# Expert weights in one DMA per expert, another order at the end, and the low halves of the split on VectorE

## What was changed

- The host lays the weights of an expert out as one row of 48 KB per partition (gate-and-up part 0, part 1, down) in one array. The units of an expert lie side by side in the ring; the first 24 MB are loaded in the same order of units as before, so the units that expert 0 uses are now 9, 10, 11.
- Group 1 is refilled in units as before. Groups 2 to 6 are loaded whole: one DMA of 6 MB per expert, after both halves of the down product that used its place, with one semaphore for the expert.
- In group 7 the refills are in units; gate and up of its third and fourth expert come before the down weights of both, and only the fourth's down unit, the last load, is in 1 MB halves. TensorE does gate and up of the fourth before down of the third, and fills a wait with four idle products (`turn_over`); there are two buffers for the turned hidden values.
- In groups 0 to 6 the scatter comes after both halves of the down product.
- The output leaves in two DMAs of 512 KB, one issued by SyncE and one by ScalarE.
- The low parts 6, 8, 10 and 12 of the split are made by VectorE, in its order, and no longer by GpSimd.

```diff
-EXPERT_UNITS = [(11, 7, 8), (10, 6, 9), (1, 2, 0), (3, 4, 5)]
+EXPERT_UNITS = [(9, 10, 11), (6, 7, 8), (0, 1, 2), (3, 4, 5)]
...
-POOL_LO = (6, 8, 10, 12)
...
-    gate_up = np.asarray(inputs["w_gate_up"])[0].reshape(EXPERTS, 2, CT, P, 2 * FF).transpose(0, 1, 3, 2, 4)
+    gate_up = np.asarray(inputs["w_gate_up"])[0].reshape(EXPERTS, 2, CT, P, 2 * FF).transpose(0, 3, 1, 2, 4)
     down = np.asarray(inputs["w_down"])[0].reshape(EXPERTS, CT, P, 2, 512).transpose(0, 2, 3, 1, 4)
-    return {"in_w_gate_up": np.ascontiguousarray(gate_up).reshape(EXPERTS, 2, P, UNIT),
-            "in_w_down": np.ascontiguousarray(down).reshape(EXPERTS, P, UNIT)}
+    return np.concatenate([gate_up.reshape(EXPERTS, P, 2 * UNIT), down.reshape(EXPERTS, P, UNIT)], axis=2)
...
+            def load_whole(e, j):
+
+                u = EXPERT_UNITS[j][0]
+                sp.dma_start(ring[:, u * UNIT:(u + 3) * UNIT], w_expert[e]).then_inc(whole_loaded[j], 16)
...
+            def refill_gate_up(g, j, by_sides):
+
+                for part in range(2):
+                    sp.wait_ge(gu_used, 4 * BATCH * g + (4 * (j - BATCH) + 2 * part + 2))
+                    if by_sides and part:
+                        load_expert(BATCH * g + j, j, part)
+                    else:
+                        load_part(BATCH * g + j, j, part)
+
+            def refill_down(g, j, by_sides):
+
+                sp.wait_ge(y_done, 2 * BATCH * g + (2 * (j - BATCH) + 2))
+                if by_sides:
+                    load_expert(BATCH * g + j, j, 2)
+                else:
+                    load_part(BATCH * g + j, j, 2)
+
             def refill(g, last):
 
+                for j in range(BATCH - 2 if last else BATCH):
+                    refill_gate_up(g, j, False)
+                    refill_down(g, j, False)
+                if last:
+                    refill_gate_up(g, BATCH - 2, False)
+                    refill_gate_up(g, BATCH - 1, False)
+                    refill_down(g, BATCH - 2, False)
+                    refill_down(g, BATCH - 1, True)
+
+            refill(1, False)
+            with sp.Fori(2, BATCHES - 1) as g:
                 for j in range(BATCH):
-                    for part in range(2):
-                        sp.wait_ge(gu_used, 4 * BATCH * g + (4 * (j - BATCH) + 2 * part + 2))
-                        if last and j == BATCH - 1 and part:
-                            load_expert(BATCH * g + j, j, part)
-                        else:
-                            load_part(BATCH * g + j, j, part)
-                    if last and j == BATCH - 1:
-                        for side in range(2):
-                            sp.wait_ge(y_done, 2 * BATCH * g + (2 * (j - BATCH) + side + 1))
-                            load_expert(BATCH * g + j, j, 2, (side,))
-                    else:
-                        sp.wait_ge(y_done, 2 * BATCH * g + (2 * (j - BATCH) + 2))
-                        load_part(BATCH * g + j, j, 2)
-
-            with sp.Fori(1, BATCHES - 1) as g:
-                refill(g, False)
+                    sp.wait_ge(y_done, 2 * BATCH * g + (2 * (j - BATCH) + 2))
+                    load_whole(BATCH * g + j, j)
             refill(BATCHES - 1, True)
...
-            for h in range(NH):
-                for cb, done in enumerate((final_act, final_dve)):
-                    sp.wait_ge(done, h + 1)
-                    sp.dma_start(out_d[:, h, 512 * cb:512 * cb + 512], fin[:, h, 512 * cb:512 * cb + 512]
-                                 ).then_inc(stored, 16)
-            sp.wait_ge(stored, 2 * 16 * NH)
+                    sp.dma_start(ring[:, 0:3 * UNIT], w_expert[e]).then_inc(ov_loaded, 16)
+            sp.wait_ge(final_act, 1)
+            sp.wait_ge(final_dve, 1)
+            sp.dma_start(out_d[:, 0], fin[:, 0]).then_inc(stored, 16)
+            sp.wait_ge(stored, 16 * NH)
...
+            def await_unit(g, j, part, passes):
+
+                u = EXPERT_UNITS[j][part]
+                if passes is None:
+                    if part == 0:
+                        pe.wait_ge(whole_loaded[j], 16 * g - 16)
+                else:
+                    if passes == 0:
+                        pe.wait_ge(loaded[u][0], 16)
+                    pe.wait_ge(loaded[u][1], 16 * passes + 16)
...
+            group(0, 0)
+            group(1, 1)
+            with pe.Fori(2, BATCHES - 1) as g:
+                group(g, None)
+
+            g = BATCHES - 1
+            begin_group(g)
+            expert(g, 0, 2)
+            expert(g, 1, 2)
+            gate_up(g, 2, 2)
+            await_y(2 * (EXPERTS - 2))
+            turn_hidden(g, 2)
+            gate_up(g, 3, 2)
+            pe.wait_ge(hidT_ready, EXPERTS - 1)
+            turn_hidden(g, 3)
+            turn_over(4)
+            pe.wait_ge(hidT_ready, EXPERTS)
+            down_whole(g, 2, 2)
+            u = EXPERT_UNITS[3][2]
+            pe.wait_ge(loaded[u][0], 32)
+            await_y(2 * (EXPERTS - 1) - 1)
+            down(g, 3, 0)
+            scatter(g, 0, (0,))
+            pe.wait_ge(loaded[u][1], 48)
+            down(g, 3, 1)
+            scatter(g, 0, (1,))
+            scatter(g, 1, range(NH))
...
+            act.wait_ge(final_act, 2)
+            act.wait_ge(final_dve, 2)
+            nc.scalar.dma_start(out_d[:, 1], fin[:, 1]).then_inc(stored, 16)
...
-            pool.wait_ge(conv_done, 1)
-            split_lo(6)
-            split_lo(8)
-            split_lo(10)
-
...
             turned_lo("Tm", ms_, "norm_mem")
+            split_lo(6)
             split_lo(7)
...
             link(V.scalar_tensor_tensor(gate_i, gate_i, 1.0, xc, ALU.add, ALU.mult))
+            split_lo(8)
             split_lo(9)
...
                 plain(f"Tqk{c}", qkT[:, 2 * c:2 * c + 2])
+            split_lo(10)
             split_lo(11)
...
             V.tensor_reduce(soft[:, 8:16], p1, AX.X, ALU.max, negate=True).then_inc(smax, 1)
+            split_lo(12)
             split_lo(13)
```

More of the change, by code:

```diff
@@ L200, with block_kernel @@
 READS_IN_A = list(_reads)
-def block_kernel(nc, x, mem, dense, w_gate_up, w_down, norm_final, early, late, out):
+def block_kernel(nc, x, mem, dense, w_expert, norm_final, early, late, out):
     with ExitStack() as ctx:
@@ L225, in block_kernel @@
         small = sb("small", [P, 9 * P])
+        more_hidT = sb("more_hidT", [P, P])
         take, gtake = (small[:, a:a + NH * P].rearrange("p (h e s) -> p h e s", h=NH, e=BATCH) for a in (0, 2 * P))
@@ L229, in block_kernel @@
         give = small[:, 4 * P:6 * P]
-        th, hid, hidT = (small[:, a:a + P] for a in (6 * P, 7 * P, 8 * P))
+        th, hid = (small[:, a:a + P] for a in (6 * P, 7 * P))
+        hidTs = (small[:, 8 * P:9 * P], more_hidT)
         rankm_more = sb("rankm", [P, NH, EXPERTS + BATCH])
@@ L339, in block_kernel @@
         loaded = [[sem(f"loaded{u}_{side}") for side in range(2)] for u in range(UNITS)]
+        whole_loaded = [sem(f"whole_loaded{j}") for j in range(BATCH)]
         filled = [sem(f"filled{b}") for b in range(BANKS)]
@@ L342, in block_kernel @@
         raw_loaded = [sem(f"raw_loaded{r}") for r in range(RAW)]
-        w_hi, w_lo, w_lo_pool = sem("w_hi"), sem("w_lo"), sem("w_lo_pool")
+        w_hi, w_lo = sem("w_hi"), sem("w_lo")
         w_lo_first = sem("w_lo_first")
@@ L423, in await_split @@
         def await_split(eng, m):
[L425 to L428, removed]
+            eng.wait_ge(w_lo, m + 1)
         def await_half_used(eng, m):
@@ L445, in load_expert, with load_unit @@
                     n = slice(HALF * side, HALF * side + HALF)
-                    src = (w_gate_up[e, part] if part < 2 else w_down[e])[:, n]
-                    sp.dma_start(unit(u)[:, n], src).then_inc(loaded[u][side], 16)
+                    sp.dma_start(unit(u)[:, n], w_expert[e][:, UNIT * part:UNIT * part + UNIT][:, n]
+                                 ).then_inc(loaded[u][side], 16)
             def load_part(e, j, part):
                 u = EXPERT_UNITS[j][part]
-                src = w_gate_up[e, part] if part < 2 else w_down[e]
-                sp.dma_start(unit(u), src).then_inc(loaded[u][1], 16)
+                sp.dma_start(unit(u), w_expert[e][:, UNIT * part:UNIT * part + UNIT]).then_inc(loaded[u][1], 16)
+            def load_unit(u, sides=range(2)):
+                j = [u in units for units in EXPERT_UNITS].index(True)
+                load_expert(j, j, EXPERT_UNITS[j].index(u), sides)
+            def load_whole(e, j):
+                u = EXPERT_UNITS[j][0]
+                sp.dma_start(ring[:, u * UNIT:(u + 3) * UNIT], w_expert[e]).then_inc(whole_loaded[j], 16)
             def load_half(m):
@@ L472, in _ @@
                 if m == UNIT_11_AT:
-                    load_expert(0, 0, 0)
+                    load_unit(11)
                 if m == MIXER_DONE_AT:
                     await_fill(sp, "out7")
-                    load_expert(0, 0, 1)
-                    load_expert(0, 0, 2)
+                    load_unit(7)
+                    load_unit(8)
                 load_half(m)
```

(235 more changed lines are left out.)

## The computation

```python
h = h + hybrid_mixer(rms_norm(h, norm_mix), w_in, ...)
h = h + memory_cross_attention(rms_norm(h, norm_cross), mem, norm_mem, w_xq, w_xkv, w_xo)
h = h + hier_moe(rms_norm(h, norm_ffn), ...)
return rms_norm(h, norm_final)

def hier_moe(xn, ...):                       # 32 experts, D 1024, FF 512
    # grp: best of 4 groups; top_i: 2 best of its 8 experts; gates: their weights
    def expert_block(args):
        e, xb = args
        gate, up = jnp.split(xb @ w_gate_up[e], 2, axis=-1)
        return (jax.nn.silu(gate) * up) @ w_down[e]
```

## The kernel as it stood

| | |
|---|---|
| median of 3 runs | 668.65 us |
| profiled execution | 666.09 us |
| its span | 664.3 us |
| PE busy | 515.4 us (78%) |
| DVE busy | 236.3 us (36%) |
| ACT busy | 181.3 us (27%) |
| POOL busy | 42.0 us (6%) |
| DMA | 237.93 MB, mean 358 GB/s |
| chain that ended last | PE 44%, DMA 38%, SPq 11% |

### One profiled run, no edit

How to read it: one execution, slowest core, us unless ns; L and a number is a source line. 1 busy time by engine, 2 the same in 40 slices (tenths; PEclk the granted TensorE clock), 3 DMA queues, 4 the chain that set the end, 5 groups by cost and what they waited for, 6 DMA issues and landing times.

```text
span 664.3 us, 13610 instructions
## 1 busy us (share of the span) xinstructions
PE 515.4 (78%) x5794; PEld 381.9 (57%) x5794; DVE 236.3 (36%) x518; ACT 181.3 (27%) x399; POOL 42.0 (6%) x25
## 2 busy tenths in 40 slices
PE   3999999999999887888756846865585576558654
PEld 3988998789888655555433533533363344335432
DVE  3796987664654632222210311211021112112113
ACT  6559557264442112021110100011011001010103
POOL 2033431200000000000000000000000000000000
PEclk9999999999999999899977987988799779779879
DMA  8754834396578799999999999999999999999993
GB/s 357 283 199 177 318 135 178 131 403 230 190 279 356 296 374 428 431 427 427 427 427 431 427 431 427 428 427 427 430 428 431 428 427 427 427 431 429 427 419 148
DMA packets 21899, 237.93 MB, mean 358 GB/s; under 512 B 2417, under 2 KB 2545, under 8 KB 3953
## 3 DMA queue, kind: packets, MB, share of 16 engines
q1 hardware_dynamic: 21872, 237.55, 86.5%
HBM read 236.49 MB, written 1.05 MB: 358 GB/s over the span
## 4 chain that ended last, share of the span: by engine, by line
PE 44%; DMA 38%; SPq 11%; DVE 3%; ACT 1%; issue 1%; POOL 1%; ACTq 0%; DVEq 0%
DMA ring<-in_w_gate_up 29%; PE psum L593 15%; SPq L453 11%; PE psum L579 10%; DMA ring<-in_w_down 8%; PE psum L865 6%; PE psum L894 3%; PE psum L839 2%; PE psum L827 2%; DMA landing<-in_dense 1%; PE psum L750 1%; PE psum L727 1%; PE psum L562 1%; SPq L447 1%; PE psum L771 1%
## 5 line engine op out<-in xcount | busy, mean ns | idle before, releaser
L865 PE MATMUL psum<-ring,xg 128*32 128x256 f32 x2048 | 139.6, 420 | 66.0 <-DMA ring<-in_w_gate_up 59.7
L865 PEld LDWEIGHTS psum<-ring,xg 128*32 128x32 f32 x2048 | 73.5, 118 | 119.1 <-issue 82.5
L593 PE MATMUL psum<-split_w,split_act 128*128 128x512 f32 x432 | 101.9, 393 | 1.2 <-DVE res L1458 1.2
L894 PE MATMUL psum<-ring,small 128*32 128x128 f32 x2048 | 80.7, 319 | 23.7 <-DMA ring<-in_w_down 16.0
L593 PEld LDWEIGHTS psum<-split_w,split_act 128*128 128x128 f32 x432 | 80.3, 188 | 18.5 <-DVE res L1458 1.6
L894 PEld LDWEIGHTS psum<-ring,small 128*32 128x32 f32 x2048 | 67.6, 128 | 40.3 <-issue 26.8
L1691 DVE COPY ybuf<-psum 32x128 f32<-32x128 f32 x128 | 37.2, 291 | 121.9 <-PE psum L894 121.1
L1155 ACT ACTIVATE small<-psum 128x128 f32<-128x128 f32 x32 | 8.9, 277 | 239.7 <-PE psum L865 239.7
L579 PE MATMUL psum<-split_act,split_w 128*128 128x256 f32 x576 | 70.1, 284 | 0.9 <-DVE split_act L1287 0.9
L956 ACT ACTIVATE split_w<-landing 128x2048 fp32r<-128x2048 f32 x30 | 57.3, 1914 | 49.2 <-PE psum L593 26.0
L1274 DVE TENSOR_TENSOR split_w<-landing,split_w 128x2048 fp32r<-128x2048 f32 x25 | 60.3, 2413 | 29.3 <-ACT split_w L956 29.3
(11 more groups left out here) (178 smaller groups left out, 342.5 us busy)
## 6 DMA issues: line engine op xcount, KB each, us to landing
ring<-in_w_gate_up SPq DMA_DIRECT2D x55, 2048.0 KB, 49.3
ring<-in_w_down SPq DMA_DIRECT2D x27, 2048.0 KB, 49.4
landing<-in_dense SPq DMA_DIRECT2D x30, 1024.0 KB, 5.7
ring<-in_w_gate_up SPq DMA_DIRECT2D x18, 1024.0 KB, 7.5
ring<-in_w_down SPq DMA_DIRECT2D x10, 1024.0 KB, 11.8
res<-in_x SPq DMA_DIRECT2D x2, 512.0 KB, 3.6
work<-in_mem SPq DMA_DIRECT2D x1, 1024.0 KB, 11.3
out<-ring SPq DMA_DIRECT2D x4, 256.0 KB, 2.4
```

The costliest lines, as they stand in the source:

```text
L593: i = mm(b, src[t][:, k0 + k, P * h:P * h + P], w[a][:, k, :], start=first and k == 0 and n == 0, stop=last and k == CT - 1 and n == 2)
L865: i = mm(half[SLOTS * strip:SLOTS * strip + SLOTS], xg[:, CT * part + k, SLOTS * j:SLOTS * j + SLOTS], w[:, k, :, P * strip:P * strip + P] ...
L894: i = mm(bank((HY, GATHER)[side])[SLOTS * strip:SLOTS * strip + SLOTS, 0:P], hidT[:, SLOTS * k:SLOTS * k + SLOTS], w[:, side, k, P * strip ...
```

## On the chip

The kernel needs nearly the same time, 0.49% less.

| | before | after |
|---|---|---|
| median of 20 runs | 668.88 us (665.46 to 671.40) | 665.87 us (663.62 to 669.05, and one of 853.08) |
| ratio | 1 | 0.9951, 95% interval 0.9935 to 0.9967 |
| profiled execution | 666.09 us | 664.22 us |
| its span | 664.3 us | 662.4 us |

The kernel is 0.5% faster, 3.0 us between the medians. The run of 853.08 us had a granted clock of 0.557 where the others had 0.91 to 0.94, and is left out of the ratio. The profiled execution of before was one of its faster ones, so this pair of traces holds 1.9 us of the difference.

The account below looks back on a forecast made before the run. The stream of expert weights was taken to set the pace, DMA engines always busy at 429 GB/s from 350 to 450 us. Sum: 668.65 - 4 - 2.5 - 0.5 = 661.7 us, said as 662; range 657 to 667.5 us.

Parts of the forecast that it names:

- Rate of the stream: Expert-weight loads of groups 2 to 6: 48 KB rows save a fixed 0.02 us per row; up to 6.6 us, counted 4 us.
- The end: Last down product: with down weights loaded last, its second half follows their landing instead of starting at 653.97 us; 2.5 us less.
- The output: Output issues at the kernel's end: two instead of four, which take 1.81 us; about 0.5 us less.
- The early stage: Four splits moved to VectorE, 9.1 us: part given back beside GpSimd's splits, PE runs ahead; no gain, no loss.
- The rival: Early splits delay PE and the stream's start by 9 us, long rows bring nothing: about 675 us; slower given 0.10.

## Looking back

### Why the prediction was right in direction and wrong in size

A time of 662 us was forecast, 6.7 us less; measured were 665.87 us, 3.0 us less by the medians. That lies in the stated range of 657 to 667.5 us, but the forecast's sum counted 7.0 us of gain: 2.1 us too much at the end, 1.2 in the rate of the stream and 0.5 in the output. The main cause of the measured gain is the length of the rows that the DMA engines read and write: with the same 6 MB DMAs cut from rows of 48 KB into rows of 16 KB the kernel took 668.49 us, 1.0002 of before, and with rows of 8 KB 672.13 us.

- **Rate of the stream (4 us were counted): right in mechanism, somewhat too large.** It was read as a fixed cost per row, 0.02 us, from a window of 10 us at the end of the kernel before, where rows of 8 KB came at 415 GB/s. The rows themselves took 314.4, 614.7 and 1819.8 ns for 8, 16 and 48 KB: 12.2 ns fixed, and 602.5 ns for each 16 KB. Three rows of 16 KB take 24 ns more than one of 48 KB. The packets' times add up to some 3 ns a packet more than the 16 engines had, so they overlap by as much; that leaves 18.5 ns, and times 160 rows of 48 KB per engine an estimate of 3.0 us. By the rates, 125.8 MB take 293.6 us at 428.5 GB/s and 290.8 at 432.6: 2.8 us. The trace has 2.4 us of it at 590 us; the medians of the kernel with 16 KB rows and of after differ by 2.6 us. The window was a poor source because it was short. It counts packets by their start; of what moved within it the rate was 419 GB/s, and rows of 8 KB held 422 over 240 us. From 422 and 428.5 GB/s the same reading gives 0.01 us a row and not 0.02.
- **The end (2.5 us were counted): this is the step that failed.** The prediction put the last landing at 651.2 us, from the bytes that a window still showed, and the product that needs it at 653.97 us, so that moving the down weights to the back would let it start 2.5 us sooner. The bytes give the mean of 16 engines; the slowest landed its last packet at 652.62 us, so the product stood only 1.35 us behind it. And this product, the second half of the last down product, comes behind the copies and a scatter of the first half in either order: 2.92 us between the halves before and after. In after it still started 0.93 us behind the landing (652.00 and 651.07 us). What the order can give is that the first half no longer waits for hidden work, and that wait was short: with the old order put back the first half started 1.56 us ahead of the last landing, in the kernel after 1.99 us. It was worth 0.4 us. By the medians the old order cost 1.3 us (667.17 and 665.87 us, with overlapping intervals). With 16 KB rows and the new order the kernel came out level with before, and the interval (from 0.9983) leaves at most 1.1 us to all of the change but the rows. So 2.5 us do not fit, unless another part of the change cost as much, and no run shows such a cost.
- **The output (0.5 us was counted): nothing.** From the end of VectorE's last operation to the end of the span it took 3.9 us with four DMAs (660.43 to 664.3) and 4.0 us with two (658.39 to 662.4). What the issues save, the landing takes: 256 KB landed 2.4 us after issue, 512 KB 2.6 us on SyncE's queue and 3.6 on ScalarE's.
- **The early stage (no gain, no loss): right, as far as can be seen.** With the four low parts on GpSimd again the kernel took 665.75 us, as after. VectorE was then busy 235.4 us, and 234.2 in after with the four splits on it, so all of their 9.1 us came back on VectorE itself. From 56 to 112 us PE was busy for all 56 us in both kernels.
- **The rival (the splits hold up PE and long rows bring nothing, 675 us)** fell on both counts: the splits cost nothing that can be seen, and the long rows brought 2.6 us.

So the sum should have been 2.8 + 0.4 = 3.2 us, and 3.0 us were measured. That the two agree so closely is partly luck, as each median is good to about 1 us.

The Trainium skill, "DMA: Bandwidth & Descriptors", section "Where 436 GB/s comes from", puts the ceiling of the 16 ports at 435.2 GB/s. The rows here agree: without their fixed part 16 KB in 602.5 ns on 16 engines are 435 GB/s. From 428.5 GB/s nothing beyond 1.5% was to be had by longer rows.

### What to carry to other kernels

Where DMA engines are busy without gaps, read the time of single rows by size: two sizes give the fixed part, and the fixed part times the rows saved per engine bounds what longer rows can bring; here that was about 1% of the stage. Read a landing by the slowest engine and not by the mean rate, and before counting a reordering at the end as a gain, look for work that stands between the landing and the last instruction in either order. Time a change of half a per cent by many runs, as the clock in the tail alone moved one run by 3 us.

### What the runs showed of the hardware

VectorE did more splits in less time. In the kernel after it was busy 234.2 us (518 instructions); with only the four splits given back to GpSimd it was busy 235.4 us (514), though the four take 9.1 us. The timeline of before shows why; GpSimd, then VectorE:

```profile
65.60 5.52 POOL L1205 TENSOR_TENSOR split_w<-landing,split_w 128x2048 fp32r<-128x2048 f32 x1 [9.78 <-ACT split_w L956]
```

```profile
66.68 5.53 DVE L1384 TENSOR_TENSOR work<-work 128x1024 f32<-128x1024 f32 x1
```

The same multiplication in after, with no GpSimd split beside it:

```profile
66.89 1.23 DVE L1468 TENSOR_TENSOR work<-work 128x1024 f32<-128x1024 f32 x1
```

The multiplication ended at 72.21 us, 1.1 us after the GpSimd split (71.12 us), about what it takes alone: it stood still for as long as the other ran. The Trainium skill, "SBUF — State Buffer", section "SBUF: two separate sides", says that of a VectorE operation with two SBUF inputs and a GpSimd operation that reads SBUF the one that starts first takes their shared port pair for its whole instruction while the other fully blocks; these rows agree. It bought no time here, as PE set the pace of that stage. Before, then after:

```profile
56.00:112.00 56.00, 56.00 (x430) 52.54 (x430) 47.84 (x49) 37.63 (x67) 17.77 (x7) 1.00 0.46 173
```

```profile
56.00:112.00 56.00, 56.00 (x429) 52.66 (x429) 45.84 (x41) 38.14 (x67) 7.67 (x5) 1.00 0.47 172
```
